# Differential attention with queries on partitions, row maxima, one value product, and the next head's projections between its steps

## The diff under test

The cores of a pair now own alternate blocks of 128 tokens (even and odd blocks), so each core's 8 query blocks see 2, 4, ... 16 key blocks of the sequence. Scores have 128 queries on partitions and all their keys along the free axis, in up to four banks. The mask (a triangle, and a core-dependent block) is added by a product; VectorE takes row maxima; ScalarE takes the exponential with its sum. VectorE combines both components into one weight matrix (still to be divided), TensorE transposes it in tiles of 128, VectorE copies the tiles, and one chain of products with v gives a block's output. The norm of a head works on these blocks and is transposed back afterwards. The projections of the next head (behind head 7: two channels of the convolution) are placed between the steps as "fills", groups of 16 x 512 columns in two banks; those of head 0 stand in the statistics of the mixing norm and after it. The own tokens after that norm have two columns of padding before each block, which hold the convolution's halo, so its halo products are gone and two of its three projections stream 1,040 columns.

```diff
+CT = ((0, 390), (390, 390), (780, 260))
...
+QORDER = (7, 6, 5, 4, 3, 2, 1, 0)
+BEHIND = {7: (2, 2), 6: (2, 2), 5: (2, 1), 4: (2, 1), 3: (1, 1), 2: (1, 1), 1: (1, 0), 0: (1, 0)}
...
+def head_fills(hd):
+    out = []
+    for o in (1, 0):
+        out += [('K', hd, comp, o, t) for comp in range(2) for t in range(2)]
+        out += [('V', hd, o, pair) for pair in range(4)]
+    return out + [('Q', hd, comp, t) for comp in range(2) for t in range(2)]
...
+            def fill_group(fill):
+                n, kind = FNUM[fill], fill[0]
+                bank = PS[6 + n % 2]
+                if n >= 2:
+                    e.wait_ge(*after(*evacuated(FILLS[n - 2])))
+                else:
+                    e.wait_ge(*after('xup', 1, 3, 15, n))
...
+                elif kind == 'V':
+                    _, hd, o, pair = fill
+                    bv = weights(('v', hd)).rearrange("p (k m) -> p k m", k=16)
+                    for half in range(2):
+                        b = 2 * pair + half
+                        for kc in range(16):
+                            mm = e.matmul(bank[:, half * 256:(half + 1) * 256], HPB[:, kc, b, :] if o else HMB[:, kc, b, 2:130],
+                                          bv[:, kc, :], start=kc == 0, stop=kc == 15)
...
+            def scores(hd, i, comp):
+                if comp == 0 and i == QORDER[0]:
+                    e.wait_ge(*after(*evacuated(('Q', hd, 1, 1))))
+                out = scores_of(i, comp)
+                n = 256 * (i + 1)
+                for k0 in range(0, n, 512):
+                    k1 = min(n, k0 + 512)
+                    e.matmul(out[:, k0:k1], QT[hd % 2][:, comp, i * 128:(i + 1) * 128], KT[hd % 2][:, comp, k0:k1],
+                             start=True, stop=k1 < n)
+                e.matmul(out[:, n - 256:n], IDENT, MASK, start=False, stop=True).then_inc(done('sc', hd, i, comp), 1)
...
+            def transposes(hd, i, part):
+                n = min(8, 2 * (i + 1) - 8 * part)
+                for k in range(n):
+                    kb = 8 * part + k
+                    mm = e.transpose(bank_bf(4, 1024)[:, k * 128:(k + 1) * 128], P1[INUM[hd, i] % 2][:, kb * 128:(kb + 1) * 128], IDENT)
+                mm.then_inc(done('tr', hd, i, part), 1)
+            def values(hd, i):
+                n = 2 * (i + 1)
+                for kb in range(n):
+                    mm = e.matmul(PS[5][:, 0:256], AT[:, kb * 128:(kb + 1) * 128], VB[hd % 2][:, kb, :], start=kb == 0, stop=kb == n - 1)
+                mm.then_inc(done('pv', hd, i), 1)
...
+            def head_out(hd):
+                for dvc in range(2):
+                    if dvc == 0:
+                        e.wait_ge(*after('yb', hd, 7))
+                    else:
+                        e.wait_ge(*after('yev', hd, 0))
+                    for i in range(8):
+                        mm = e.transpose(bank_bf(4, 1024)[:, i * 128:(i + 1) * 128], YB[:, i, dvc * 128:(dvc + 1) * 128], IDENT)
+                    mm.then_inc(done('ytr', hd, dvc), 1)
...
+            def finish(hd, i, fills):
+                if (hd, i) == ITEMS[0]:
+                    pass
+                elif QORDER.index(i) == 2 and hd > 0:
+                    e.wait_ge(*after('yev', hd - 1, 1))
+                else:
+                    ph, pi = ITEMS[INUM[hd, i] - 1]
+                    e.wait_ge(*after('atev', ph, pi, int(pi > 3)))
+                e.wait_ge(*after('comb', hd, i))
+                transposes(hd, i, 0)
+                for fill in fills[:1]:
+                    fill_group(fill)
+                e.wait_ge(*after('atev', hd, i, 0))
+                if i > 3:
+                    transposes(hd, i, 1)
+                for fill in fills[1:]:
+                    fill_group(fill)
+                if i > 3:
+                    e.wait_ge(*after('atev', hd, i, 1))
+                if (hd, i) != ITEMS[0]:
+                    e.wait_ge(*after('u', *ITEMS[INUM[hd, i] - 1]))
+                values(hd, i)
...
+                rest = behind(hd)
+                for n, i in enumerate(QORDER):
+                    first, second = ([f for _, f in zip(range(k), rest)] for k in BEHIND[i])
+                    num = INUM[hd, i]
+                    if num > 0:
+                        e.wait_ge(*after('exp', *ITEMS[num - 1], 1))
+                    scores(hd, i, 0)
+                    if i <= 3:
+                        scores(hd, i, 1)
+                    for fill in first:
+                        fill_group(fill)
+                    if i > 3:
+                        e.wait_ge(*after('exp', hd, i, 0))
+                        scores(hd, i, 1)
+                    if num > 0:
+                        finish(*ITEMS[num - 1], second)
+                    else:
+                        for fill in second:
+                            fill_group(fill)
+                    if n == 1 and hd > 0:
+                        ph, pi = ITEMS[num - 1]
+                        e.wait_ge(*after('atev', ph, pi, int(pi > 3)))
+                        head_out(hd - 1)
...
-            stats('mixo')
+            stats('mixo', 4)
+            for fill in head_fills(0)[8:]:
+                if FNUM[fill] == 8:
+                    e.wait_ge(*after('halo'))
+                fill_group(fill)
...
+            def exponentials(hd, i, comp):
+                num = INUM[hd, i]
+                n = 256 * (i + 1)
+                if comp == 0 and num >= 2:
+                    ph, pi = ITEMS[num - 2]
+                    e.wait_ge(*after('tr', ph, pi, int(pi > 3)))
+                elif comp == 1 and num >= 1:
+                    e.wait_ge(*after('comb', *ITEMS[num - 1]))
+                e.wait_ge(*after('max', hd, i, comp))
+                e.activation(out=P2[:, 0:n] if comp else P1[num % 2][:, 0:n], in_=scores_of(i, comp), func=AF.Exp,
+                             bias=NEGMAX[:, comp, i:i + 1], scale=1.0, accum_out=LSUM[:, hd % 2, comp, i:i + 1]
+                             ).then_inc(done('exp', hd, i, comp), 1)
...
+            def maxima(hd, i, comp):
+                e.wait_ge(*after('sc', hd, i, comp))
+                e.tensor_reduce(out=NEGMAX[:, comp, i:i + 1], in_=scores_of(i, comp), axis=mybir.AxisListType.X, op=ALU.max, negate=True
+                                ).then_inc(done('max', hd, i, comp), 1)
...
+                e.scalar_tensor_tensor(out=p1, in0=P2[:, 0:n], scalar=CL[:, i:i + 1], in1=p1, op0=ALU.mult, op1=ALU.add
+                                       ).then_inc(done('comb', hd, i), 1)
...
+            def transposed(hd, i, part):
+                n = 128 * min(8, 2 * (i + 1) - 8 * part)
+                e.wait_ge(*after('tr', hd, i, part))
+                e.tensor_copy(out=AT[:, part * 1024:part * 1024 + n], in_=bank_bf(4, n)).then_inc(done('atev', hd, i, part), 1)
...
+            e.tensor_scalar(out=HMB[:, :, :, 0:2], in0=HPB[:, :, :, 126:128], scalar1=FLAG, scalar2=None, op0=ALU.mult).then_inc(done('halo0'), 1)
+            e.tensor_scalar(out=HTMP, in0=HPB[:, :, 0:7, 126:128], scalar1=NFLAG, scalar2=None, op0=ALU.mult).then_inc(done('halo1'), 1)
+            e.wait_ge(*after('halo1'))
+            e.wait_ge(*after('halo0'))
+            e.tensor_tensor(out=HMB[:, :, 1:8, 0:2], in0=HMB[:, :, 1:8, 0:2], in1=HTMP, op=ALU.add).then_inc(done('halo'), 1)
...
+def own_tokens(odd):
+    return np.arange(2048).reshape(8, 2, 128)[:, odd].reshape(-1)
```

More of the change, by code:

```diff
@@ L100, in weight_order, with conv_fills, behind, evacuated @@
     return order
[L103 to L115, removed]
+def head_fills(hd):
[4 more added lines that the diff above has]
+    return out + [('Q', hd, comp, t) for comp in range(2) for t in range(2)]
+def conv_fills(c):
+    out = []
+    for k in range(3):
+        out += [('cC', c, k), ('cU', c, k)]
+    return out + [('cB', c, t) for t in range(2)]
+FILLS = [f for hd in range(8) for f in head_fills(hd)] + conv_fills(0) + conv_fills(1)
+FNUM = {f: n for n, f in enumerate(FILLS)}
+def behind(hd):
+    return iter(head_fills(hd + 1) if hd < 7 else conv_fills(0) + conv_fills(1))
+def evacuated(fill):
+    return {'cU': 'cu', 'cB': 'yc'}.get(fill[0], 'fev'), *(fill[1:] if fill[0] in ('cU', 'cB') else fill)
+def items():
+    return [(hd, i) for hd in range(8) for i in QORDER]
+ITEMS = items()
+INUM = {x: n for n, x in enumerate(ITEMS)}
 def build():
@@ L137, in emit @@
         A = es.enter_context(nc.sbuf_tensor("arena", [128, 103 * 1024], BF16))
-        PS = [es.enter_context(nc.psum_tensor(f"ps{i}", [128, 512], F32))[:, :] for i in range(8)]
+        PSA = es.enter_context(nc.psum_tensor("ps", [128, 4096], F32))[:, :]
+        PS = [PSA[:, 512 * i:512 * i + 512] for i in range(8)]
         M = Marks(nc, es, known)
@@ L160, in emit @@
         m = o_MISC
[L161 to L163 removed]
+        CST = bf(m, 512); m += 512
+        ONES, IDENT, MASK = CST[:, 0:128], CST[:, 128:256], CST[:, 256:512]
         PRM = fp(m, NP); m += al(2 * NP)
[L165 removed]
+        RS = [fp(m + i * 1024, 512) for i in range(2)]
```

(241 more changed lines are left out.)

344 lines of the change are left out of this document (124 added, 220 removed).

## What the kernel has to compute

```python
x = x + 0.5 * swiglu(rms_norm(x, g1), wg1, wu1, wd1)       # D_FF 5504
h = rms_norm(x, mix_norm)
q, k, v, gate_b, gate_c, u, ga, gc = split(h @ w_mix_in)   # 8 heads, two q/k of 128 each, v of 256
# for each block of 128 queries, keys 0..q1, causal, both components c = 0, 1:
sc = einsum('bhcqd,bhckd->bhcqk', q * 128**-0.5, k);  p = softmax(where(causal, sc, -inf))
a  = p[:, :, 0] - lam * p[:, :, 1];                   o = a @ v
ya = rms_norm(o, diff_subln, 1e-5) * (1 - lam_init) @ w_attn_out
yc = (gate_b * causal_depthwise_conv3(gate_c * u, conv_w)) @ w_conv_out
x = x + (sigmoid(ga + b0) * ya + sigmoid(gc + b1) * yc) @ w_mix_out
x = x + cross_attention(rms_norm(x), rms_norm(mem))        # 4 heads
x = x + 0.5 * swiglu(rms_norm(x, g2), wg2, wu2, wd2)
return rms_norm(x, final_norm)
```

## The kernel as it stood

| what | value |
|---|---|
| time, median of three (lowest) | 5176.01 us (5174.91) |
| the profiled execution: its own time, its span | 5177.18 us, 5175.6 us |
| busy: TensorE, VectorE, ScalarE | 4753.7, 1209.2, 769.2 us |
| mean granted clock of TensorE, over the span | 0.961 |
| ScalarE, PSUM 128x512 to SBUF; 128x256 exponential | 595 ns; 376 ns |
| VectorE, PSUM 128x512 times a tile | 686 ns |
| two-column halo products of the convolution, 512 of them | 17.3 us busy |
| the chain that ended last: TensorE, VectorE, DMA | 89%, 5%, 2% |

### Profiler output for the unedited kernel

One profiled execution on the slowest core, in us unless ns is written; L12 is line 12 of the kernel. 1 busy time (PEld: TensorE's weight loads), 2 busy tenths in 40 slices (PEclk: granted clock), 3 DMA queues, 4 the chain that ended last, 5 costly groups with the idle time before them and its releaser, 6 DMA issues.

```text
span 5175.6 us, 62301 instructions; the slowest of 8 cores (5163.5 to 5175.6 us)
## 1 busy us (share of the span) xinstructions
PE 4753.7 (92%) x24736; PEld 2379.7 (46%) x24736; DVE 1209.2 (23%) x1711; ACT 769.2 (15%) x1686; POOL 258.0 (5%) x490
## 2 busy tenths in 40 slices
PE   4999999779999996999999989999999689999995
PEld 1444444324444442666666664444443234444442
DVE  2111110421110113233333332221112541111103
ACT  1000000110000001333333330000001110000001
POOL 0000000000000000000000000000000000000000
PEclk9999999889999997999999999999999689999998
DMA  5363645533544536111111014444446323535433
GB/s 116 56 96 56 95 61 80 83 88 58 96 66 76 84 57 126 26 25 26 26 26 26 17 17 74 74 74 78 75 80 143 65 46 57 97 55 92 79 58 93
DMA packets 82935, 352.08 MB, mean 68 GB/s; under 512 B 8032, under 2 KB 10208, under 8 KB 62560
## 3 DMA queue, kind: packets, MB, share of 16 engines
q0 software_dynamic: 69984, 303.69, 35.9%
q1 hardware_dynamic: 12672, 44.40, 2.7%
HBM read 634.94 MB, written 16.78 MB: 126 GB/s over the span
## 4 chain that ended last, share of the span: by engine, by line
PE 89%; DVE 5%; DMA 2%; issue 2%; ACT 1%; another core or an unknown queue 0%; DVEq 0%; ACTq 0%; SPq 0%; POOLq 0%
PE ps L258 34%; PE ps L283 18%; PE ps L275 17%; PE ps L356 5%; PE ps L375 4%; PE ps L312 3%; DVE arena L613 3%; PE ps L339 2%; PE ps L299 2%; PE ps L314 2%; DVE arena L610 1%; DMA arena<-x_prev 1%; ACT arena L487 1%; DMA xspill<-arena 1%; PE ps L469 1%
## 5 line engine op out<-in xcount | busy, mean ns | idle before, releaser
L258 PE MATMUL ps<-arena 128*128 128x512 bf16 x8256 | 1797.2, 381 | 45.6 <-DVE arena L613 45.6
L258 PEld LDWEIGHTS ps<-arena 128*128 128x128 bf16 x8256 | 810.4, 98 | 1030.3 <-issue 65.1
L283 PE MATMUL ps<-arena 128*128 128x512 bf16 x4224 | 921.2, 380 | 9.5 <-DVE arena L637 4.5
L275 PE MATMUL ps<-arena 128*128 128x512 bf16 x4128 | 892.9, 379 | 19.0 <-DVE arena L624 19.0
L283 PEld LDWEIGHTS ps<-arena 128*128 128x128 bf16 x4224 | 411.4, 98 | 504.0 <-issue 16.2
L275 PEld LDWEIGHTS ps<-arena 128*128 128x128 bf16 x4128 | 403.0, 98 | 508.9 <-issue 24.6
L624 DVE TENSOR_TENSOR arena<-ps,arena 128x512 bf16<-128x512 f32 x258 | 166.6, 686 | 1615.8 <-PE ps L258 1615.8
L807 POOL DMA_DIRECT2D arena<-wbig x485 | 257.1, 530 | 4831.6 <-PE ps L258 1911.1
L506 ACT ACTIVATE arena<-ps 128x512 f32<-128x512 f32 x258 | 140.4, 595 | 2344.0 <-PE ps L258 2344.0
L631 DVE SCALAR_TENSOR_TENSOR arena<-ps,arena 128x512 f32<-128x512 f32 x384 | 247.6, 687 | 663.9 <-PE ps L275 663.9
L312 PE MATMUL ps<-arena 128*128 128x256 bf16 (+1 forms) x1664 | 315.2, 273 | 12.6 <-ACT arena L548 12.6
(11 more groups left out here) (82 smaller groups left out, 1399.8 us busy)
## 6 DMA issues: line engine op xcount, KB each, us to landing
arena<-wbig POOLq DMA_DIRECT2D x157, 1024.0 KB, 9.5
arena<-wbig POOLq DMA_DIRECT2D x136, 512.0 KB, 5.1
arena<-wbig POOLq DMA_DIRECT2D x144, 352.0 KB, 5.0
arena<-wbig POOLq DMA_DIRECT2D x48, 320.0 KB, 4.6
arena<-x_prev SPq DMA_DIRECT2D x4, 2048.0 KB, 47.8
arena<-x_own SPq DMA_DIRECT2D x4, 2048.0 KB, 16.7
xspill<-arena SPq DMA_DIRECT2D x1, 8192.0 KB, 36.0
arena<-xspill SPq DMA_DIRECT2D x4, 2048.0 KB, 26.6
```

Source lines behind the costliest of these rows:

```text
L258: mm = e.matmul(PS[2 * a + t], bv[:, a, kc, :], H[:, kc, tsl(t)], start=kc == 0, stop=kc == 15)
L275: mm = e.matmul(PS[b + t], bv[:, jj, :], ACTB[:, jj, tsl(t)], start=jj == 0, stop=jj == nj - 1)
L283: mm = e.matmul(PS[bank + t], bv[:, kc, :], src[:, kc, tsl(t)], start=kc == 0, stop=kc == 15)
```

## Timing with the edit

Change in run time: -4.1%.

The changed kernel takes 4961.2 us (two executions: 4961.22 and 4961.46) where the kernel before takes 5176.0: ratio 0.9586, 95% interval 0.9545 to 0.9627. The predicted 4935 us was 26 us too low; the range 4885 to 5000 holds the time. In some executions (four of six of the changed kernel, 5063 to 5577 us, and six of twelve of the kernel before) the cores of one die, or of both, are granted a lower clock and take longer; those are left out, and where a profile has such cores another core is shown: after, core 5, which took 4959.1 us.

A forecast was written before the change was run, and what follows sets the result against it. The prediction took TensorE to bound the kernel almost everywhere. Its terms, 190 (heads) + 38 (head 0) + 15 (convolution) - 8 (head 7's end), gave about 235 us saved; it predicted 4935 us, range 4885 to 5000.

The forecast's parts named there:

- main cause: Inside a head: TensorE bounds it, and attention's work there falls from 48.2 us to about 25, a gain of 23.
- maxima and exponentials: In a head's attention: for a 2048-key block, 2 to 2.5 us each, hidden behind two projections of about 3.5 us.
- strongest way to no gain: Padded, strided normed tokens stream slower, or an uncovered softmax chain costs 25 to 30 us a head; then about 5150 us.
- Head 0: Before the first head's attention: its projections fill the norm's statistics and the spill wait, gaining 35 to 40 us.
- The heads: All eight heads: each takes about 104 us after the change, saving some 190 us together.
- the norm's stalls: Inside each head: TensorE's stalls for the norm, 5 us a head, go away.
- new waits: Inside each head: waits for copies of transposed tiles, the head norm's root and its output cost 6 to 8 us.
- The convolution: Two-column halo products (17.3 us) become 16 more columns, gaining about 12 us; the sum has 15.
- Head 7's uncovered end: End of head 7, which has two convolution channels inside it: costs 5 to 10 us, 8 in the sum.
- padded, strided tokens stream slower: Normed tokens, padded and strided, stream slower: one of two ways to no gain, then about 5150 us.

## Review

### Why the prediction was right in its main cause, and which terms of its sum failed

**The main cause was named rightly.** Most of the 215 us (5176.0 to 4961.2) come from TensorE having less to do in each of eight heads. The prediction argued that TensorE bounds a head and that its attention falls from 48 to about 25 us. Measured: a head's period went from 127.8 to 105.1 us (forecast: about 104), TensorE's busy time in it from 119.4 to 95.5 us, and its idle time from 8.4 to 9.6 us. Seven heads gave 160 of the 215 us.

**Two things cut that work.** With alternate ownership a head takes 72 pairs of a query block and a key block where contiguous halves needed 104; the new form has one value product for both components and no product for row sums, and pays one transpose. With the fewer blocks alone, in the old attention, a head took 118.7 us; with the new form alone, at the old block counts, 119.7; with both 105.1. The two savings, 9.1 and 8.1 us, don't add up to the 22.7 of both: with the old counts the new form's waits are 5.6 us longer, and TensorE's busy time alone fell by 14.8 us through the form and by 9.1 through the counts. The prediction summed them without telling them apart.

**Inside the heads interleaving made no gain of its own; it pays for the new form.** The prediction took it that maxima and exponentials hide behind two projections of 3.5 us. They did: in the heads with projections between the steps TensorE waited for no exponential. With the same products but all projections of a head in one lump, a head took 154.0 us and the kernel 5350.8 us, slower than before. So its strongest way to no gain, a softmax chain that isn't covered, was the right one to fear, and was too mild at 25 to 30 us a head. It is 48.9 us, 33.6 of them idle; the other 15.3 are busy time, mainly since the products run slower (14 value products 3.14 us for 1.69): after waits of up to 5.4 us for VectorE and ScalarE TensorE falls to a granted clock of 0.60 in the bare stretch, near the lower of its two levels (1.2 of 2.4 GHz). The Trainium skill ("TensorE: Matmul & The Clock Gate", section "Loop structure matters more than you think") says that the loop nest decides whether products stay at full clock. These two orders of the same products agree: over a head the granted clock is 0.97 in one and 0.78 in the other.

**The maxima stayed off the path.** A row maximum over 2048 keys takes VectorE 2.29 us. The Trainium skill ("VectorE: DVE Perf Modes", section "Rules for kernel authors") calls such a reduction the slowest operation of that engine and advises restructuring when it is on the hot path. It isn't the slowest here: the combination of both components takes 2.35 us at the same width, and over 512 columns a reciprocal takes 3.35 us where a maximum takes 0.68. VectorE is busy 48.1 of 105.1 us; the order of the products takes the reduction off that path.

**Head 0: right.** Filling the statistics of the norm and the wait for the spill with head 0's projections was forecast at 35 to 40 us; measured 38.8. With these projections put behind the norm instead, the kernel took 4978.8 us, 17.6 more, so the filled statistics and norm are worth about 18 us and the freed wait for the spill the remaining 21.

**What made the 26 us.** Six of them are subtraction: the terms add up to 235 us, and 5176 less 235 is 4941, not 4935. Three terms of the sum failed.

- The heads were sized at 190 us for eight; at 22.8 each they are 182. The forecast of 104 us a head isn't what its own terms give: 127.8, less 23 for attention and 5 for the norm's stalls, plus 6 to 8 of new waits, is 106 to 108, or 160 to 176 us saved in eight. The projections take 69.3 us of a head after the change (27.6 for k, 27.9 for v, 13.8 for q), its waits 9.7, so attention's products take 105.1 - 69.3 - 9.7 = 26.1 us where 25 were forecast. The new waits were sized too low: 9.7 us, 4.1 for copies of transposed tiles and 5.6 for the head norm and its output. What made up for both is a term that the prediction left out: before, 127.8 less 48.2 of attention and 70.6 of projections (28.1, 13.6 and 28.8) left 9.0 us a head for the norm's products and all waits outside attention, of which it counted 5. So that 104 came within 1.1 us of the measured period is partly luck.
- The convolution was said to give about 12 us and entered the sum as 15. A channel without other work went from 21.55 us (6.93 + 0.38 + 6.93 + 0.38 + 6.93) to 21.03 (14.12 + 6.91), 0.52 us, or 8 us for sixteen. The two-column products cost 0.38 us for 16, so 12.2 us went; the 64 products of 512 columns (13.86 us) in two of a channel's three projections became 96 of 390 and 260 columns (14.12), which took 4 us back.
- Head 7's uncovered end was said to cost 5 to 10 us and entered as 8. TensorE's waits in that head add up to 24.1 us in 89.6, against 9.7 in a head with projections, so 14.4 us. The end itself was sized well: the sixteen convolution fills run out before the last three items, and from there on TensorE waits 8.1 us where another head waits 2.4. The other 8.6 us stand between the convolution's products, which the prediction put at nothing: there a value product waits 4.26 us for a copy that VectorE does behind the convolution's taps.

With these, 182 + 38.8 + 8 - 14.4 is 214.

**The strided tokens cost nothing.** The fear that padded, strided tokens stream slower isn't borne out: 16 products of 512 such columns take 3.45 us, 0.216 us each, as those on plain rows do (13.61 us for 63).

### What to carry to other kernels

When TensorE is busy for over nine tenths of a stage, count its columns first: an ownership of rows that balances the causal work over the cores and a form that spares a product pay as far as their new waits stay covered, and idle time bounds what overlap can add. A softmax with row maxima needs independent products between its steps, and what it costs bare must be counted at the lower clock too. The last round of an interleaved loop has less to put behind it, and other fillers bring work for the engines that the loop waits for; price it by itself.

### What the runs showed of the hardware that was not expected

- The clock fell with the order of the work alone: a head's products at 0.97 with projections between the steps, and at 0.60 in the stretch where attention's products stand alone between waits of up to 5.4 us; 14 products of 256 columns took 1.69 and 3.14 us.
- A transpose of a 128x128 bf16 tile costs 0.056 us in a run of eight (0.45 us), and 72 such a head among the fills leave the granted clock at 0.97.
